# Attention of a hybrid decoder step: where the value products stand, and how the samples' values are formed

**Profile.** The page is one execution under the profiler, slowest core; times in us unless marked ns, Lnnn a source line. Parts: engine busy times, 40 slices in busy tenths (PEclk is TensorE's granted clock), DMA queues, the critical chain, the costliest instruction groups (busy, mean ns, idle before and its releaser), DMA issues.

```text
span 2371.4 us, 45875 instructions
## 1 busy us (share of the span) xinstructions
PE 2289.3 (97%) x17251; PEld 2226.9 (94%) x17251; DVE 1674.5 (71%) x2615; ACT 1039.2 (44%) x1804; POOL 354.9 (15%) x312
## 2 busy tenths in 40 slices
PE   8999999989999899999999999999998899999997
PEld 8999999988888799999999999999997799999997
DVE  7999933668889844999952489996246459999622
ACT  5444522445666633444432344444236424444412
POOL 0000011214455422000012100000123240000011
PEclk9999999999999999999999999999999899999998
DMA  3222222335455422222222312222231012222222
GB/s 135 89 88 89 88 91 89 128 101 163 158 168 170 135 89 98 80 88 88 89 90 88 105 64 99 88 89 88 89 122 40 24 60 90 99 88 88 88 90 75
DMA packets 63653, 230.57 MB, mean 97 GB/s; under 512 B 7392, under 2 KB 7520, under 8 KB 63392
## 3 DMA queue, kind: packets, MB, share of 16 engines
q1 hardware_dynamic: 52560, 187.72, 23.0%
q0 software_dynamic: 10704, 41.10, 5.6%
q10 hardware_dynamic: 288, 0.37, 0.0%
HBM read 216.57 MB, written 14.56 MB: 97 GB/s over the span
## 4 chain that ended last, share of the span: by engine, by line
PE 79%; DVE 8%; issue 6%; ACT 4%; POOL 1%; DMA 1%; DVEq 0%; POOLq 0%; ACTq 0%; SPq 0%
PE psum L494 36%; PE psum L568 30%; PE psum L531 8%; ACT hhi L1010 1%; PE psum L728 1%; POOL probs L2135 1%; PE psum L723 1%; DVE part L1483 1%; DVE hloB L1478 1%; DVE cacc L1662 1%; DVE opraw_own L1445 1%; PE psum L922 1%; ACT th L1122 1%; DVE wlo L1413 1%; DVE wlo L1455 0%
## 5 line engine op out<-in xcount | busy, mean ns | idle before, releaser
L1413 DVE TENSOR_TENSOR wlo<-wraw,whi 128x1024 fp32r<-128x1024 f32 x197 | 270.0, 1371 | 323.1 <-ACT whi L974 318.6
L974 ACT ACTIVATE whi<-wraw 128x1024 fp32r<-128x1024 f32 x189 | 199.9, 1057 | 584.1 <-PE psum L494 557.5
L568 PE MATMUL psum<-Blo,whi 128*128 128x288 f32 x1216 | 363.0, 299 | 0.0
L568 PE MATMUL psum<-Bhi,wlo 128*128 128x288 f32 x1216 | 360.8, 297 | 0.0
L568 PE MATMUL psum<-Bhi,whi 128*128 128x288 f32 x1216 | 359.1, 295 | 0.0
L494 PE MATMUL psum<-hhi,whi 128*128 128x288 f32 x1408 | 304.0, 297 | 1.5 <-issue 1.3
L494 PE MATMUL psum<-hhi,wlo 128*128 128x288 f32 x1408 | 302.8, 296 | 0.0
L568 PE MATMUL psum<-Bhi,ophi_own 128*128 128x288 f32 x912 | 271.5, 298 | 13.4 <-DVE part L1483 7.7
L568 PE MATMUL psum<-Blo,ophi_own 128*128 128x288 f32 x912 | 269.2, 295 | 0.0
L568 PE MATMUL psum<-Bhi,oplo_own 128*128 128x288 f32 x912 | 268.5, 294 | 0.0
L568 PEld LDWEIGHTS psum<-Bhi,whi 128*128 128x128 f32 x1216 | 229.8, 189 | 0.0
(11 more groups left out here) (312 smaller groups left out, 5085.6 us busy)
## 6 DMA issues: line engine op xcount, KB each, us to landing
wraw<-w SPq DMA_DIRECT2D x349, 512.0 KB, 3.4
A<-cum_rows POOLq DMA_DIRECT2D x16, 576.0 KB, 4.0
h0s<-ssm_state POOLq DMA_DIRECT2D x16, 512.0 KB, 4.9
h0T<-ssm_state_t POOLq DMA_DIRECT2D x16, 512.0 KB, 5.2
ssm_s<-h0s POOLq DMA_DIRECT2D x16, 512.0 KB, 3.8
x<-x_in SPq DMA_DIRECT2D x8, 288.0 KB, 7.2
y<-ybuf SPq DMA_DIRECT2D x8, 288.0 KB, 2.7
kv_kept<-cache_kv POOLq DMA_DIRECT2D x1, 1920.0 KB, 8.9
```

What stands on the lines that cost most here:

```text
L568: last = pe.matmul(of_p[p], wt[:, cols], m[:, p, k, :], start=k == 0 and i == 0, stop=k == NK // 2 - 1 and i == 2)
L974: act.activation(whi[n % 2][:], wraw[RAW[n]][:], ACT.Copy).then_inc(weights_hi, 1)
L1413: dve.tensor_tensor(wlo[n % 2][:], wraw[RAW[n]][:], whi[n % 2][:].bitcast(F32), ALU.subtract).then_inc(weights_lo, 1)
```

**Old kernel.**

- median of 3 runs: 2372.85 us (2371.7 to 2377.82)
- profiled execution: 2373.24 us, span 2371.4 us
- TensorE matmul busy: 2289.3 us, 97%
- VectorE busy: 1674.5 us, 71%
- ScalarE busy: 1039.2 us, 44%
- GpSimd busy: 354.9 us, 15%
- mean granted TensorE clock: 0.984 of full speed

**Task.**

```python
D_MODEL, SEQ, DEC_BATCH, DEC_SEQ = 1024, 512, 8, 8
WINDOW, ATT_HEAD_DIM, N_Q_HEADS, N_KV_HEADS = 128, 64, 16, 4

def sink_alibi_attention(q, k, v, dist, valid, sinks):
    s = jnp.einsum('...qkgd,...skd->...kgqs', q, k).astype(jnp.float32) * (ATT_HEAD_DIM ** -0.5)
    s = s - alibi_slopes()[:, :, None, None] * dist
    s = jnp.where(valid, s, -jnp.inf)
    sink_col = jnp.broadcast_to(sinks..., s.shape[:-1] + (1,))
    p = jax.nn.softmax(jnp.concatenate([s, sink_col], axis=-1), axis=-1)[..., :-1]
    return jnp.einsum('...kgqs,...skd->...qkgd', p.astype(v.dtype), v)

# layer 1: x += 0.5*swiglu; q = h @ attn_w_q; o = attention (prompt: bands of two 128-key blocks;
# samples: 128 cached keys and 8 new ones); x += o @ attn_w_o; x += 0.5*swiglu; final rmsnorm
```

**Change tried.** The value products of a pair move from the end of a step into the next step's projection unit, behind its second k tile. Both heads' turned probabilities use the same two PSUM banks, one after the other. After the eighth step `last_values` puts the left halves of the first two o tiles, k tile by k tile, among the last pairs' value products, the samples' scores and the last pair's turns, in place of `sample_attention`. The last pair's second copy of turned probabilities goes to VectorE. The samples' softmax is done in two parts of four samples. The samples' values are no longer the 64 columns of probabilities by a 128-column operand of V, twice per sample and kv pair, with the new tokens' V reloaded from memory; V is a 64-column operand, the cached part of each sample and kv head has 32 columns of probabilities, and the new tokens' part is one product of 256 columns per kv head, over probabilities that VectorE spreads with a block mask.

```diff
+        psn = att("psn", [P, S])
...
-        PTn = att("PTn", [DEC_SEQ, DEC_BATCH, P])
+        PTn = att("PTn", [S, DEC_BATCH, P])
...
-        def sample_out(kp, h):
-            own = bank[3 + kp][HD * h:HD * (h + 1), :].rearrange("p (b k r) -> p k b r", b=DEC_BATCH, k=2)[:, h]
-            return own.rearrange("p b (g t) -> p g b t", g=QH // KVH)
+        def sample_out(kp):
+            return bank[1 + 2 * kp][:, 0:256].rearrange("p (b g t) -> p g b t", b=DEC_BATCH, g=QH // KVH)
+        def sample_of(t, kp):
+            return t[:, kp:NK:2, SEQ:T].rearrange("p g (b t) -> p g b t", b=DEC_BATCH)
...
+                    if middle is not None and k == 1:
+                        middle()
...
+                elif b == 6:
+                    pe.wait_ge(pt_ready, 2 * j + 1)
...
-                def body(g, kp, first=False):
+                def body(g, kp, first=False, values=True):
                     j = 2 * g + kp
                     pe.wait_ge(evicted, m + j + (1 if first else 2))
                     unit(n + kp, 2 * g, NK, 0, tiles_of(xhi), tiles_of(xlo), 0, True, True, (xg_lo, NK * XG["q"]) if first else None,
-                         norm_after=NORM["q"] if first else None)
+                         norm_after=NORM["q"] if first else None,
+                         middle=(lambda: weigh_values(j - 2, kp)) if values else None)
                     if first:
                         turn_keys_values()
                         pe.wait_ge(kv_kept, 3)
@@ -876,18 +885,13 @@
                         turn_probs(j - 1, 0, 6)
                     scores(j, kp)
                     if not first:
-                        turn_probs(j - 1, 1, 0)
-                        weigh_values(j - 1, 1 - kp)
-                body(0, 0, first=True)
-                body(0, 1)
+                        turn_probs(j - 1, 1, 6)
+                body(0, 0, first=True, values=False)
+                body(0, 1, values=False)
                 with pe.Fori(1, QH // KVH) as g:
                     body(g, 0)
                     body(g, 1)
-                sample_scores()
-                turn_probs(NK - 1, 0, 6)
-                turn_probs(NK - 1, 1, 4)
-                weigh_values(NK - 1, 1)
...
+            def o_products(d, half, ks, first=False, end=False):
+                n = PLAN["o"] + d
+                pe.wait_ge(weights_lo, n + 1)
+                for k in ks:
+                    pe.wait_ge(o_lo, k + 1 if half == 0 else NK + k % 2 + 1)
+                    for i, (wt, src) in enumerate(((whi, ohi), (whi, olo), (wlo, ohi))):
+                        last = pe.matmul(acc[:, 2 * d + half, 0:HALF], wt[n % 2][:, k * P:(k + 1) * P],
+                                         src[:, k, half * HALF:(half + 1) * HALF],
+                                         start=first and k == ks[0] and i == 0, stop=end and k == ks[-1] and i == 2)
+                return last
+            def turn_samples():
+                for part in range(2):
+                    pe.wait_ge(sp_ready, part + 1)
+                    for b in range(4 * part, 4 * part + 4):
+                        last = pe.transpose(bank[4 + part][:, (b % 4) * P:(b % 4 + 1) * P], psam[:, b, 0:WINDOW], ident)
+                    last.then_inc(sp_turned, 1)
+                pe.wait_ge(sn_ready, 2)
+                pe.transpose(bank[7][0:S, 0:P], psn[:], ident).then_inc(sp_turned, 1)
+            def weigh_samples():
+                pe.wait_ge(vsam_loaded, 16)
+                pe.wait_ge(spn_ready, 1)
+                for kv in range(KVH):
+                    kp, rows = kv // 2, slice(HD * (kv % 2), HD * (kv % 2 + 1))
+                    pe.matmul(bank[1 + 2 * kp][rows, 0:256], kvsam[:, (KVH + kv) * HD:(KVH + kv + 1) * HD],
+                              PTn[:, :, 32 * kv:32 * kv + 32], start=True, stop=False)
                 for b in range(DEC_BATCH):
-                    pe.transpose(psum[:, 5 + b // 4, (b % 4) * P:(b % 4 + 1) * P], psam[:, b, 0:WINDOW], ident)
...
+                    pe.wait_ge(spt_ready, b // 4 + 1)
+                    for kv in range(KVH):
+                        kp, rows = kv // 2, slice(HD * (kv % 2), HD * (kv % 2 + 1))
+                        last = pe.matmul(bank[1 + 2 * kp][rows, 32 * b:32 * b + 32],
+                                         Vsam[:, b, kv * HD:(kv + 1) * HD], PTs[:, b, 32 * kv:32 * kv + 32],
+                                         start=False, stop=b == DEC_BATCH - 1)
+                last.then_inc(spv_done, 1)
+            def last_values():
                 pe.wait_ge(evicted, TILE["o"] + 2)
-                half_tile(0, 0)
...
+                o_products(0, 0, range(0, 3), first=True)
+                weigh_values(NK - 2, 0)
+                sample_scores()
+                o_products(0, 0, range(3, 6))
+                o_products(1, 0, range(0, 2), first=True)
+                pe.wait_ge(ssoft, 3)
+                turn_probs(NK - 1, 0, 6)
+                o_products(1, 0, range(2, 5))
+                pe.wait_ge(soft, 4 * 2 * NK)
+                turn_probs(NK - 1, 1, 4)
+                o_products(1, 0, range(5, 7))
+                o_products(0, 0, range(6, 7))
+                weigh_values(NK - 1, 1)
+                turn_samples()
+                o_products(0, 0, range(7, 8), end=True)
+                weigh_samples()
+                o_products(1, 0, range(7, 8), end=True)
+                by_pair = (0, 2, 4, 6, 1, 3, 5, 7)
+                o_products(0, 1, by_pair, first=True, end=True).then_inc(units_done, 1)
+                o_products(1, 1, by_pair, first=True, end=True).then_inc(units_done, 1)
...
-            sample_attention()
-            residual("o", [NK], tiles_of(ohi), tiles_of(olo), o_lo, 4, done=1)
+            last_values()
+            residual("o", [NK], tiles_of(ohi), tiles_of(olo), o_lo, 2, done=1)
...
-                def copy_probs(j, odd):
-                    for h, b in enumerate((6, odd)):
+                def copy_probs(j, heads=2):
+                    for h in range(heads):
                         act.wait_ge(p_turned, 2 * j + h + 1)
                         act.wait_ge(pv_done, j)
                         act.activation(PT[:, h, :, :].rearrange("p t q -> p (t q)"),
-                                       psum[:, b:b + 2, :].rearrange("p b n -> p (b n)")[:, 0:(2 * NC - 1) * P],
+                                       psum[:, 6:8, :].rearrange("p b n -> p (b n)")[:, 0:(2 * NC - 1) * P],
                                        ACT.Copy).then_inc(pt_ready, 1)
...
-                copy_probs(NK - 1, 4)
+                copy_probs(NK - 1, 1)
                 sample_exponentials()
                 out_hi(NK - 1)
             def sample_exponentials():
                 act.wait_ge(ssoft, 5)
+                act.activation(sesink[:], snmax[:], ACT.Exp, bias=att_col(SINK_S, 0)).then_inc(sp_exp, 1)
                 for b in range(DEC_BATCH):
                     act.activation(psam[:, b, :], ssam[:, b, :], ACT.Exp, bias=snmax[:, b:b + 1],
                                    accum_out=srsum[:, b:b + 1]).then_inc(sp_exp, 1)
-                act.activation(sesink[:], snmax[:], ACT.Exp, bias=att_col(SINK_S, 0)).then_inc(sp_exp, 1)
             def sample_attention():
-                act.wait_ge(sp_turned, 1)
-                act.activation(PTs[:].rearrange("p b r -> p (b r)").rearrange("p (a n) -> p a n", a=2), psum[:, 5:7, :],
-                               ACT.Copy).then_inc(spt_ready, 1)
-                for i, b in enumerate((7, 2)):
-                    act.activation(PTn[:, 4 * i:4 * i + 4, :].rearrange("p b r -> p (b r)"), bank[b][0:DEC_SEQ, :],
+                for part in range(2):
+                    act.wait_ge(sp_turned, part + 1)
+                    act.activation(PTs[:, 4 * part:4 * part + 4, :].rearrange("p b r -> p (b r)"), bank[4 + part],
                                    ACT.Copy).then_inc(spt_ready, 1)
                 act.wait_ge(spv_done, 1)
                 for kp in range(2):
-                    for h in range(2):
-                        rows = slice(HD * h, HD * (h + 1))
-                        act.activation(ohi[rows, kp:NK:2, SEQ:T].rearrange("p g (b t) -> p g b t", b=DEC_BATCH),
-                                       sample_out(kp, h), ACT.Copy).then_inc(o_hi, 1)
+                    act.activation(sample_of(ohi, kp), sample_out(kp), ACT.Copy).then_inc(o_hi, 1)
...
+                    if last:
+                        sample_bias()
                     denominator(j, 1)
                 dve.wait_ge(att_cleared, 1)
                 dve.wait_ge(att_loaded, 16)
                 body(0, 0, first=True)
                 body(0, 1)
-                with dve.Fori(1, QH // KVH) as g:
+                with dve.Fori(1, QH // KVH - 1) as g:
                     body(g, 0)
                     body(g, 1)
-                sample_softmax()
+                body(QH // KVH - 1, 0)
+                body(QH // KVH - 1, 1, last=True)
+                sample_maximum()
```

(68 more changed lines are left out.)

**After the run.** Run time went down by 1.2%.

The changed kernel takes 2345.03 us (median of 4 runs, 2342.89 to 2347.32) against 2372.27 us for the kernel before beside it (2371.03 to 2377.82). The ratio is 0.9881, with a 95% interval from 0.9869 to 0.9893: 27 us less, some 25 to 31. The profiled execution took 2346.55 us, with a span of 2344.5 us at a mean granted clock of 0.987.

What follows compares the result with a forecast made beforehand. TensorE's own order was taken to set the time where the change acts. Gains of 7 (loop), 12 (samples' values) and 11.3 us, less 5.5 (waits) and 1.5 (clock), gave 23 us: 2349.5 us, range 2343 to 2357.

Steps and rivals of the forecast that it cites:

- a gain of 12: Samples' values behind the loop: 17.1 us before, 5 us by estimate in the new form of 64 short and 8 longer instructions.
- the price of a short instruction: Samples' values: each of the 64 short instructions put at 60 ns, the time of a 64-column value instruction in the loop.
- The wait in the loop: Loop step: TensorE's 1.01 us wait for ScalarE's copy of the second head's turned probabilities vanishes seven times, 7 us.
- 11.3 us gross with shorter transposes: Behind the loop: 5.8 us of waits, about 3 of clock, 1 for new tokens' transposes, 1.5 of half tiles at half clock.
- new waits: Behind the loop: TensorE still waits for bias, samples' weights, spreading, last low part, and parts before right halves; 5 to 6 us.
- a second fall of the clock: Stretch of small products behind the loop: the clock may fall again, allowed for with 1.5 us.
- the sum of the waits that go: Behind the loop: o products fill TensorE's waits of 3.3 us for GpSimd and 2.5 us for VectorE, 5.8 us.
- VectorE's bias: Behind the loop: TensorE still waits for this, one of the remaining waits put at 5 to 6 us together.
- The way to the other side: `last_values`: small products and waits keep half clock, its some 26 us cost 26 more, about 2374 us; slower by over 0.3%: 0.02.
- the rest behind the loop: Behind the loop without the samples' values: 11.3 us gained, less 5.5 us of waits and 1.5 us of clock.

**Why the prediction was right, and which terms were off.**

The time was forecast at 2349.5 us, between 2343 and 2357, and faster; 2345.03 us was measured. The gain forecast was 23 us, and 27 us came.

**The main cause is the form of the samples' values.** On the kernel before, the 64-column operands alone brought 2372.96 to 2356.86 us, and TensorE's time for these values fell from 17.1 to 3.0 us. With operands 128 columns wide in the new scheme 10 of the 16 us were lost again (2367.04 us): an instruction took 104 ns instead of 31 ns at full clock. Of the 14.1 us, by estimate, 5.6 us are the width, 3.0 us the fewer columns and the joint product for the new tokens, and 5.5 us the granted clock, which was at half (1.2 GHz) for 13.6 of the old form's 17.1 us.

In the changed kernel the values take 5.46 us, because the clock is at half there; the forecast had 5 us and hence a gain of 12, measured 11.6. That it came so near is luck: 60 ns was taken as the price of a short instruction, from an instruction at full clock, and at full clock it is 31 ns; half speed made it 56.

The Trainium skill says, in "TensorE: Matmul & The Clock Gate", section "LDWEIGHTS (loading the stationary operand)", that a weight load takes its column count over 1.2 in ns and that the number of contraction rows does not matter. By estimate from it a load takes 107 ns for 128 columns and 53 for 64. At full clock 104 ns agrees and 31 ns lies below; at half clock 128 columns took 196 ns (5.50 us for 28) and 64 columns 56 (3.56 us for 64). There the measurements decide. On the rows the trace agrees: before the change, the weight loads of the samples' values over 8 rows and over 128 rows took 270 and 275 ns, each in the mean over both levels of the clock.

**The wait in the loop.** It was said that one wait of 1.01 us would vanish seven times, 7 us. Each of six steps became 1.15 us shorter, and with the seventh wait that makes about 8 us: the wait, and about 0.1 to 0.3 us of hand-over that was not counted. With the value products moved and nothing else the kernel took 2365.93 us, 7 us less.

**Interleaved left halves.** It was said that they fill gaps and bring full clock back, 11.3 us gross with shorter transposes, and that new waits would take 5.5 us and a second fall of the clock 1.5 us. This is where the forecast was 3 us too careful: the new waits are 0.33 + 0.17 + 2.00 = 2.5 us, and the sum of the waits that go had left out 1.01 us, for ScalarE's copy ahead of the last pair's value products. There is none for VectorE's bias, and none before the right halves, as one last left-half group stands there. The fall of the clock came as feared and was larger. With the left halves back as blocks, the samples' values took 3.0 us and not 5.46, and the 27 products behind them 137 ns each (6.61 us for 48), 3.7 us, and not 1.02 + 4.93 = 5.95. That is 4.7 us of clock cost, set at 1.5 us; 2 us more of it were covered by the 5 us for the values, which take 3.0 at full clock.

**Half speed behind the loop.** The half-speed time did not only move, it shrank. The kernel before has 26.7 us at half clock there, in two stretches, and the changed kernel 10.0 us in one. The second stretch lay over the samples' values and what follows them. With the 64-column operands alone it is gone, and with 128-column operands in the new scheme it is back (17.0 and 9.9 us), so it went with the form of the values and not with the interleaving; with the left halves as blocks 9.9 us are at half clock.

**What the interleaving is worth.** Close to nothing by itself: with the left halves as blocks the kernel took 2345.75 us, and the trace's difference is 1.55 us. It removes 3.1 us of waits and moves the half-speed stretch from the last pair's turns to the samples' values and right halves. The gain credited to it belongs mostly to its companions. With the 64-column operands alone, the stretch from the last pair's scores to the third o tile is 39.61 us; in the changed kernel with the left halves as blocks it is 36.52 us. What differs between these two behind the loop is mainly VectorE's and ScalarE's order: the samples' bias ahead of the last denominator, the last copy on VectorE, the softmax in two parts. The wait of 2.59 us ahead of the samples' transposes is gone with it, and the half-speed stretch is 9.9 us and not 13.4. No run took these three apart, and a half-speed stretch also differs in length between single traces of the same work, so how much each is worth stays open.

**The way to the other side** was a clock at half through most of the stretch behind the loop, with 2374 us. The mechanism was there, from the samples' values into the right halves, but not its extent: 10.0 of the 35.0 us between the last pair's scores and the third o tile.

**The sum by terms.** From the first turn of keys and values to the third o tile the traces have 148.97 us before and 122.17 us now, 26.8 us less. About 8 us of it are the loop and its seventh wait (forecast 7), 11.6 us the samples' values (12), and some 7 us the rest behind the loop (4.3).

**What to carry to other kernels.**

When a full-width operand is loaded for a few moving columns, and half of the product is thrown away, cut the operand to what is used and join what can be joined over a mask. A fill of waits has to be judged with the granted clock over the whole stretch: products taken from a later block can leave that later block with a wait and a slow clock of its own, as here the samples' values (5.46 us against 3.0). Sum the waits and the half-speed time of both kernels before a gain is credited.

**What the runs showed of the hardware that was not expected.**

- Halving the stationary operand from 128 to 64 columns made a short float32 product 3.4 times as fast at full clock (104 to 31 ns), not twice, and 3.5 times at half clock (196 to 56 ns). An order of heads in which fewer neighbours write different halves of the rows changed nothing at half clock (3.58 us against 3.56); at full clock it was not run.
- The clock fell in two ways. In the changed kernel it fell to 0.50 after a wait of 2.00 us, with TensorE busy for all but 2.5 us of the 35 behind the loop. It also fell with no wait at all, inside the samples' values with 128-column operands, from 1.00 before 1891 us to 0.50 after 1893 us, and so it did in the kernel before, from 1.00 before 1889.9 us to 0.50 after 1890.3. The Trainium skill says, in "TensorE: Matmul & The Clock Gate", section "What's actually happening", that a clock gate passes either half or all of the pulses by how busy the array has been. The two levels agree with the windows, and in those last two stretches the fall came with TensorE busy throughout by the profile.
- A half-speed stretch differs in length where the work is the same. Up to the samples' transposes TensorE has the same instructions behind the loop in the kernel before and in three experiments on it, and the first stretch at half clock there lasted 10.0 us before, 13.4 us with the 64-column operands alone, and 16.7 and 17.0 us with the value products inside the unit alone and with 128-column operands. Half of the difference, up to about 3 us, can stand between two single traces for that alone, by estimate.
